# Five changes of order in a transformer and state-space kernel on one core

### What does this kernel compute?

```python
for i in range(2):                                   # first_block
    mod = cond @ ada_w[i] + ada_b[i]                 # six vectors: shift, scale, gate, twice
    h = rmsnorm(x, norm_mix[i]) * (1 + sc1) + sh1
    y = windowed_gqa(h, ...) if i == 0 else dilated_attention(h, ...)   # ends in o @ w_out
    x = x + g1 * y
    h = rmsnorm(x, norm_ffn[i]) * (1 + sc2) + sh2
    x = x + g2 * swiglu(h, ffn_w_in[i], ffn_w_out[i])
x = rmsnorm(x, final_norm)
# second_block: a second norm, then one projection into u, z and four conv parts
proj = rmsnorm(x, norm_gain) @ w_in
y_ssm = s5_mixer(u_ssm, ...) * silu(z_ssm)           # needs powers of a complex matrix A, and C
y_conv = b_conv * conv3(c_conv * h_conv) * silu(z_conv)
out = rmsnorm(x + concat(y_ssm, y_conv) @ w_out, final_norm_gain)
```

### Which lines change?

The changes 3 and 4 share the table of places; otherwise each stands by itself.

1. **Output groups beside the last mixed chunk.** PE runs chunks 0 to 2 of output groups 2 and 3 before chunk 3 of groups 0 and 1, which waits for the last mixed chunk. Since banks 4 and 5 were used by alpha turn 10, a wait `alpha_read` 11 is added ahead.
2. **Norm chain by chunk.** In `mix_norm` DVE does `keep_sums(1)`, `mix_deviation(1)`, `half_factor(2, 1)` each one `half_add` earlier; `tile_lows(("q0", 4))` comes after the first two normals; `mix_low` follows one more normal behind than before; and `keep_sums(0)`, `mix_deviation(0)`, `half_factor(2, 0)` stand behind later chunks. On ACT a Sqrt of one column is put ahead of `half_square(11)`.
3. **End of the second feed-forward stage.** Down product 6 goes to place 0 in place of 2. The first conv product goes to place 2 (new table `CONV_PLACES`) and the wait ahead of the conv products is for one more addition. The low part of `("conv", 0, 1)` moves from DVE to POOL, behind POOL's 20 load issues.
4. **Spread factors and C inside tiles.** The spread runs after 5 of the 8 chunks of conv product (1, 0), C after 4 of those of (1, 1); before, they ran after (1, 0) and after (0, 3). Products (1, 0) and (1, 2) change places with each other, 2 and 0.
5. **GpSimd lows.** The low parts of `("wo", 0, 0)` and `("wo", 0, 1)` move from DVE to POOL, in four halves of 512 columns, each behind `p_ready` 27 to 30, that is behind `normalised` of tiles 26 to 29. DVE's next tile low waits for them.

```diff
-LAST_PLACES = ((2, 3, 0, 2, 3, 0, 2, 3), (2, 3, 0, 1, 2, 3, 2, 3))
+LAST_PLACES = ((2, 3, 0, 2, 3, 0, 2, 3), (2, 3, 0, 1, 2, 3, 0, 3))
+CONV_PLACES = ((2, 1, 0, 3), (2, 1, 0, 3), (0, 1, 2, 3), (0, 1, 2, 3))
+POOL_LOWS = (("wo", 0, 0), ("wo", 0, 1))
...
-        use.add(("conv", j, w), w)
+        use.add(("conv", j, w), CONV_PLACES[j][w])
...
+            def half_tile_low(name, half, t):
+                whole, high, low = tile_parts(name)
+                cols = slice(HALF * half, HALF * half + HALF)
+                if half == 0:
+                    pool.wait_ge(tile_high, SPLITS.index(name) + 1)
+                    pool.wait_ge(tile_split, SPLITS.index(name))
+                pool.wait_ge(p_ready, t)
+                ins = nc.gpsimd.tensor_tensor(low[:, cols], whole[:, cols], as_f32(high[:, cols]), ALU.subtract)
+                if half == 1:
+                    ins.then_inc(tile_split, 1)
+            for n in range(4):
+                half_tile_low(POOL_LOWS[n // 2], n % 2, 27 + n)
             pool.wait_ge(o_read, 32)
...
+            tile_lows(("conv", 0, 1))
             pool.wait_ge(ssm_landed, 16 * SSM_LOADS)
...
-            for k in (2, 3):
-                early_o(0, k)
-                early_o(1, k)
-            for i in range(2, 9):
+            early_o(0, 2)
+            early_o(1, 2)
+            pe.wait_ge(alpha_read, 11)
+            for i in (2, 3):
+                wo_group(1, i, range(3))
+            for i in range(4):
+                early_o(i, 3)
+            for i in range(4, 9):
                 wo_group(1, i)
...
-                pe.wait_ge(down_added, DOWNS + KC * STEPS - 4)
+                pe.wait_ge(down_added, DOWNS + KC * STEPS - 3)
...
+                if (j, n) == (1, 0):
+                    project_around(("conv", j, n), 5, factor_spread)
+                elif (j, n) == (1, 1):
+                    project_around(("conv", j, n), 4, turn_c)
+                else:
+                    project_h(("conv", j, n))
...
-            for j in range(8, 12):
+            for j in range(8, 11):
                 half_square(j)
+            nc.scalar.activation(dev[:, 6, 0:1], ident[:, 0:1], ACT.Sqrt)
+            half_square(11)
             half_root(2, 1)
...
                 gain_of(2)
+                keep_sums(1)
                 half_add(11)
-                keep_sums(1)
+                mix_deviation(1)
                 half_add(12)
-                mix_deviation(1)
+                half_factor(2, 1)
                 half_add(13)
-                half_factor(2, 1)
                 half_add(14)
-                tile_lows(("q0", 4))
                 mix_normal(1, 0)
                 half_add(15)
+                mix_normal(1, 1)
                 mix_low(1, 0)
-                mix_normal(1, 1)
+                tile_lows(("q0", 4))
+                mix_normal(1, 2)
+                mix_low(1, 1)
                 keep_sums(0)
-                mix_low(1, 1)
-                mix_normal(1, 2)
+                mix_normal(1, 3)
+                mix_low(1, 2)
                 mix_deviation(0)
-                mix_low(1, 2)
-                mix_normal(1, 3)
+                mix_normal(1, 4)
+                mix_low(1, 3)
                 half_factor(2, 0)
-                mix_low(1, 3)
-                for k in range(4, KC):
+                for k in range(5, KC):
                     mix_normal(1, k)
-                    mix_low(1, k)
+                    mix_low(1, k - 1)
                 mix_normal(0, 0)
+                mix_low(1, KC - 1)
                 tile_lows(("q1", 4))
...
-                    if m == 1:
-                        tile_lows(("conv", 0, 1))
...
-                    if name:
+                    if name and name not in POOL_LOWS:
                         tile_lows(name)
```

More of the change, by code:

```diff
@@ L1078, in square, with tile_lows @@
                 after(nc.gpsimd.tensor_scalar(dst_im, st2, 2.0, None, ALU.mult))
+            def tile_lows(name):
+                whole, high, low = tile_parts(name)
+                pool.wait_ge(tile_high, SPLITS.index(name) + 1)
+                pool.wait_ge(tile_split, SPLITS.index(name))
+                nc.gpsimd.tensor_tensor(low, whole, as_f32(high), ALU.subtract).then_inc(tile_split, 1)
+            tile_lows(("conv", 0, 1))
             pool.wait_ge(ssm_landed, 16 * SSM_LOADS)
@@ L1732, in first_convs, with project_around, factor_spread, turn_c @@
                             mm.then_inc(ready, 1)
+            def project_around(name, before, between):
+                dst, ready = take(name)
+                high, low = tile_of(name, KC)
+                for chunks in (range(before), range(before, KC)):
+                    mm = split_products(dst, chunks, lambda k: high[:, k, :], lambda k: low[:, k, :], lambda k: hT_high[:, k, :],
+                                        lambda k: h_low_mix[:, k, :], None, chunks[0] == 0, chunks[-1] == KC - 1)
+                    if chunks[0] == 0:
+                        between()
+                mm.then_inc(ready, 1)
+            def factor_spread():
+                dst, ready = take(("r spread",))
+                pe.wait_ge(rstd_ready, RSTD_TURN[5])
+                for i in range(TB):
+                    mm = nc.tensor.matmul(dst[:, P * i:P * i + P], r_token[:, i:i + 1].to_broadcast([P, P]), ident[:, :], start=True, stop=True)
+                mm.then_inc(ready, 1)
+            def turn_c():
+                dst, ready = take(("c^T",))
+                pe.wait_ge(ssm_landed, 16 * SSM_LOADS)
+                for r in range(2):
+                    for n in range(2):
+                        mm = nc.tensor.transpose(dst[:, 256 * r + P * n:256 * r + P * n + P], c_raw[:, r, n, :], ident[:, :])
+                mm.then_inc(ready, 1)
             first_convs()
             for j, n in CONVS[2:]:
-                project_h(("conv", j, n))
+                if (j, n) == (1, 0):
[4 more added lines that the diff above has]
+                    project_h(("conv", j, n))
                 if (j, n) == (0, 2):
@@ L1743, in _ @@
                             mm = nc.tensor.matmul(dst[:, TB * a + i:TB * a + i + 1], sq[:, P * i:P * i + P], ones[:, :], start=True, stop=True)
[L1744 to L1757, removed]
                     mm.then_inc(ready, 1)
@@ L3005, in tile_lows @@
                 whole, high, low = tile_parts(name)
+                if name == ("wo", 0, len(POOL_LOWS)):
+                    dve.wait_ge(tile_split, SPLITS.index(name))
                 dve.wait_ge(tile_high, SPLITS.index(name) + 1)
@@ L3156, in _ @@
                 gained_low(k)
+            dve.wait_ge(tile_split, SPLITS.index(LAST_SPLITS[2]))
             tile_lows(LAST_SPLITS[2])
@@ L3217, in _ @@
                 else:
-                    nc.vector.tensor_tensor(conv_y, ready(("conv", j, 0)), r_squared, ALU.mult).then_inc(acc_free[0], 1)
+                    nc.vector.tensor_tensor(conv_y, ready(("conv", j, 0)), r_squared, ALU.mult).then_inc(free(("conv", j, 0)), 1)
                     tile_lows(LAST_SPLITS[4 * j + 3])
                     copied(("conv", j, 0))
-                nc.vector.tensor_tensor(conv_v[:, 2:2 + S], conv_y, ready(("conv", j, 1)), ALU.mult).then_inc(acc_free[1], 1)
+                nc.vector.tensor_tensor(conv_v[:, 2:2 + S], conv_y, ready(("conv", j, 1)), ALU.mult).then_inc(free(("conv", j, 1)), 1)
                 dve.wait_ge(conv_tap, j + 1)
@@ L3226, in _ @@
                     tile_lows(LAST_SPLITS[4 * j + 4])
-                nc.vector.tensor_tensor(conv_y, conv_y, ready(("conv", j, 2)), ALU.mult).then_inc(acc_free[2], 1)
+                nc.vector.tensor_tensor(conv_y, conv_y, ready(("conv", j, 2)), ALU.mult).then_inc(free(("conv", j, 2)), 1)
                 tile_lows(LAST_SPLITS[4 * j + 5])
```

### What did one profiled run look like?

One profiled execution on the slowest core, in us unless ns is written; L12 is line 12 of the kernel. 1 busy time (PEld: TensorE's weight loads), 2 busy tenths in 40 slices (PEclk: granted clock), 3 DMA queues, 4 the chain that ended last, 5 costly groups with the idle time before them and its releaser, 6 DMA issues.

```text
span 2650.0 us, 35701 instructions
## 1 busy us (share of the span) xinstructions
PE 2585.7 (98%) x12914; PEld 2069.2 (78%) x12914; DVE 1882.0 (71%) x3103; ACT 1019.3 (38%) x1839; POOL 306.7 (12%) x443
## 2 busy tenths in 40 slices
PE   6999899999999999999999999999999999999998
PEld 5666588888888888677777788888888877878987
DVE  6788857877777777745656787777777776433665
ACT  5445725433333332454445453333333332111233
POOL 2011001000000000201110200000000027961000
PEclk9999999999999999999999999999999999999999
DMA  6333231111111111223232111111111121113122
GB/s 240 112 135 124 92 104 56 55 53 55 51 51 51 55 52 48 84 81 98 94 112 89 48 44 49 51 55 55 51 49 54 55 84 64 48 48 58 33 96 80
DMA packets 172108, 193.11 MB, mean 73 GB/s; under 512 B 8128, under 2 KB 136352, under 8 KB 171584
## 3 DMA queue, kind: packets, MB, share of 16 engines
q1 hardware_dynamic: 159408, 147.45, 17.2%
q0 software_dynamic: 12592, 44.21, 5.5%
HBM read 177.86 MB, written 12.58 MB: 72 GB/s over the span
## 4 chain that ended last, share of the span: by engine, by line
PE 92%; DVE 4%; ACT 2%; issue 1%; DMA 1%; SPq 0%; POOL 0%; DVEq 0%; ACTq 0%
PE psum L1210 20%; PE psum L1534 17%; PE psum L1502 10%; PE psum L1504 10%; PE psum L1503 10%; PE psum L1284 5%; PE psum L1286 4%; PE psum L1285 4%; PE psum L1364 3%; PE psum L1392 3%; PE psum L1376 2%; PE psum L1807 1%; PE psum L1808 1%; PE psum L1806 1%; PE psum L1330 0%
## 5 line engine op out<-in xcount | busy, mean ns | idle before, releaser
L2689 DVE SCALAR_TENSOR_TENSOR xT<-psum,mod,xT 128x1024 f32<-128x1024 f32 x344 | 436.2, 1279 | 141.6 <-PE psum L1534 141.6
L1534 PE MATMUL psum<-hT_high,w_low 128*128 128x512 f32 x1280 | 342.5, 389 | 1.2 <-DVE xT L2689 1.1
L1534 PEld LDWEIGHTS psum<-hT_high,w_low 128*128 128x128 f32 x1280 | 240.0, 188 | 52.3 <-DVE xT L2689 1.9
L1210 PE MATMUL psum<-hT_high,w_low 128*128 128x512 f32 x928 | 262.4, 395 | 2.3 <-DVE arena L3203 2.1
L2030 ACT ACTIVATE w_high<-wpair 128x512 fp32r<-128x512 f32 x280 | 176.3, 632 | 215.4 <-DMA wpair<-in_ffn_w_in_dram 132.1
L1210 PEld LDWEIGHTS psum<-hT_high,w_low 128*128 128x128 f32 x928 | 174.7, 190 | 41.1 <-issue 2.5
L1284 PE MATMUL psum<-hT_high,w_low 128*128 128x512 f32 x480 | 202.9, 423 | 2.8 <-DVE h_low_mix L2569 1.7
L1534 PE MATMUL psum<-h_low,w_low 128*128 128x512 f32 x640 | 197.0, 389 | 0.0
L1286 PE MATMUL psum<-hT_high,w_low 128*128 128x512 f32 x480 | 188.5, 393 | 0.0
L1285 PE MATMUL psum<-h_low_mix,w_low 128*128 128x512 f32 x480 | 187.8, 391 | 0.0
L1502 PE MATMUL psum<-hT_high,w_high 128*128 128x512 f32 x480 | 186.7, 389 | 0.0
(11 more groups left out here) (398 smaller groups left out, 5215.2 us busy)
## 6 DMA issues: line engine op xcount, KB each, us to landing
wpair<-in_ffn_w_in_dram SPq DMA_DIRECT2D x176, 256.0 KB, 2.9
wpair<-in_ffn_w_out_dram SPq DMA_DIRECT2D x87, 256.0 KB, 2.7
wpair<-in_ada_tiles_dram POOLq DMA_DIRECT2D x20, 1024.0 KB, 5.3
wpair<-in_ada_tiles_dram POOLq DMA_DIRECT2D x32, 512.0 KB, 3.6
wpair<-in_w_in_dram SPq DMA_DIRECT2D x24, 512.0 KB, 3.8
wpair<-in_b_tiles_dram SPq DMA_DIRECT2D x18, 512.0 KB, 3.4
arena<-in_ada_tiles_dram SPq DMA_DIRECT2D x8, 1024.0 KB, 16.4
wpair<-in_a_tiles_dram SPq DMA_DIRECT2D x12, 512.0 KB, 4.3
```

The source lines that it names most:

```text
L1210: mm = nc.tensor.matmul(dst[:, HALF * a:HALF * a + HALF], w(k), src(k)[:, HALF * t:HALF * t + HALF], start=first and n == 0 and w is high ...
L1534: mm = nc.tensor.matmul(dst[:, HALF * t:HALF * t + HALF], w, src[:, t, :], start=n == 0, stop=n == 2)
L2689: nc.vector.scalar_tensor_tensor(xT[:, m, :], acc[m % 2] if src is None else src, mod[:, l, 40 + m:41 + m], xT[:, m, :], ALU.mult, ALU.add ...
```

### How long did it take before?

| | |
|---|---|
| runs (3) | 2653.63 us median, 2648.72 to 2655.14 |
| profiled execution, its own time | 2651.7 us |
| its span, first to last instruction | 2650.0 us |
| mean granted PE clock | 0.997 |
| busy share of the span | PE 98%, PEld 78%, DVE 71%, ACT 38%, POOL 12% |
| chain that ended last | PE 92%, DVE 4%, ACT 2%, issue 1%, DMA 1% |

### What did the forecast say?

PE was taken as the bound, so only its gaps and clock could give time. Terms 2.9 + 3.75 + 2.75 + 5.15 + 2.2 = 16.75, less 0.35 for POOL, gave 16.4: 2653.6 to 2637.2 us, range 2630 to 2646.

### Faster or slower?

Change in run time: -0.61%.

The changed kernel takes **2635.7 us** (median of 4 runs, 2634.7 to 2636.3), the kernel before 2653.2 beside it (4 runs, 2648.7 to 2655.1): ratio 0.9939, 95% interval 0.9927 to 0.9951, faster by 17.5 us. Forecast were 2637.2, range 2630 to 2646, and "faster by over 0.3%" with 0.88. The profiled execution took 2635.5 with a span of 2633.7. Before, these were 2651.7 and 2650.0, so 16.2 and 16.3 less, for a forecast of 16.4.

What follows compares the result with a forecast made beforehand.

Steps and rivals of the forecast that it cites:

- What bounds it: PE, busy 2585.7 of 2650.0 us; no matmul is removed, so only its gaps and clock can give time.
- Part 1: Before the last mixed chunk: 4.08 us of other matmuls fill the gap of 2.86, gaining 2.9 with its restart.
- margin of 0.7: Output groups: tile for groups 6 and 7 ready at 1487.3, group 6 starts at 1488.0, so its lateness costs nothing.
- Part 2: Norm: spread at 1088.45 instead of 1089.92, low parts ready before PE asks; gain 3.75, bounds 0.6 and 4.1.
- Part 3: Second feed-forward stage's end: no wait at product 6, 1.5 at product 7, full clock; gain 2.75, bounds 1.0 and 3.1.
- Part 4: Conv products: waits of 2.08 and 1.32 around spread and C go, plus 1.75; gain 5.15, bounds 3.4 and 5.3.
- Part 5: First attention: two tile lows leave DVE's chain, POOL's halves hardly slow PSUM reads; gain 2.2, bounds 0 and 2.3.
- The prediction's other sum, with 1.27 for each half: First attention, by the port rule alone with POOL always first: 2.27 less 4 x 1.27, a loss of 2.8.
- POOL's powers: Ahead of the z products: they end at 2366.04 while PE comes at 2365.6; 0.35 taken for this wait.
- Slower: Rival, chance 0.04: PE's dense stages lose clock; gain gone below 0.991, time 2664 at 0.987.
- all bounds at their best, 17.9: Whole kernel: 17.9 off the fastest earlier run, 2648.7, gives 2630.8, the lower end of the range.
- clock terms in parts 3 and 4: Low clock going at the second feed-forward stage's end (1.7) and in conv product (0, 3) (1.7, summed as 1.75).

Runs made afterwards that it cites:

- part 1 alone: The kernel before with only two output groups' first three chunks put ahead of the last mixed chunk: 2648.8 us, ratio 0.9982.
- experiment 4: The changed kernel with POOL's four half lows started when DVE has read the chunk's last scores: 2638.9 us, ratio 0.9958.
- experiments 2 and 3: The changed kernel with the factor spread behind conv product (1, 0) again, alone (2637.5 us) and with POOL's early powers signal (2637.1 us).
- experiment 12: The changed kernel with POOL's early signal, an earlier copy of sums, the last norm's one-column matmuls in two halves, spread behind seven chunks: 2632.7 us.
- experiment 1: The changed kernel with POOL signalling PE once the last power of C is computed, not behind phase tables and memset: 2633.6 us, ratio 0.9936.

### Why was the prediction right?

- **What bounds it:** right. No matmul was removed, and the gain is idle time, restarts and 3.2 of clock.
- **Part 1:** 2.9 forecast, 2.87 in the stage, but not as I had it. I gave the tile for groups 6 and 7 a margin of 0.7 and put its cost at nothing. Its high part starts at 1479.47, in the times of before 1485.56 (I said 1485.0), and its low part ends at 1481.79, 1487.88 in those times (1487.3). PE loads the first weights of group 6 right behind it, and the second of two matmuls comes 0.28 late (0.90 for two, 0.61 elsewhere):

```profile
1481.51 0.90 PE L1235 MATMUL psum<-hid_high,w_low 128*128 128x512 f32 x2
...
1481.90 0.19 PEld L1235 LDWEIGHTS psum<-hid_high,w_low 128*128 128x128 f32 x1 [0.44 <-issue]
```

All other traces with the whole change have this row too (0.76 to 0.96 for two); part 1 alone, where the low part ends at 1487.33, has not, and gains 3.15. So the margin was not there in the whole, and 0.28 was paid out of a gap that was worth more than the 2.9. What I put at nothing as well was the clock, on one row; four other traces show that row to be the exception, and part 1 alone gained 4.6 (its interval takes in 2.9).
- **Part 2:** 3.75, measured 3.79. Spread at 1088.35 in the times of before (1088.45), one gap of 1.42 (1.3), no low-part wait.
- **Part 3:** 2.75, measured 2.86; wait at product 7 1.35 (1.5), none at product 6. Its 1.7 for the clock holds only where the old gap brings the low clock, 3 of 5 traces: 2.3 in the medians.
- **Part 4:** 5.15, measured 5.4, with 0.5 of two restarts that I left out of the sum. Here too 1.6 of clock hang on the execution (5 of 7).
- **Part 5:** 2.2, measured 2.27. DVE's operations kept their length, but the bound below was too mild: I took 0.57 per half as the worst, experiment 4 shows 1.02. With POOL's start 2 us earlier, beside the small operations, the part is lost. The prediction's other sum, with 1.27 for each half, came nearer.
- **POOL's powers:** named as what is late next, right; 0.35 forecast, 0.87 measured. POOL's start moved with the stage (-8.42, as the stage's -8.38) and its end by 8.62: DVE's earlier sums freed 0.2, where I had hoped for 1 to 2. PE came 8.3 earlier than that stage (2.86 and 5.4), and I had 7.9.
- **Slower,** by the clock in dense stages: nothing of it, the mean granted clock went from 0.997 to 0.998.
- **The range:** "all bounds at their best, 17.9" is added up wrongly; the bounds that I state give 17.7 (2.9, 4.1, 3.1, 5.3, 2.3), so a lower end of 2631.0. The measured time lies far from it.

The sum was right in part because errors cancel. In before's profiled execution two of three large gaps carried the low clock, about the share of all traces (12 of 17), so the total of the clock terms in parts 3 and 4 (3.45) was that of three gaps at the mean (3 x 12/17 x 1.6 = 3.4), although no term alone was. And a load at the second feed-forward stage that lands late in some executions (a gap of 0.3 to 1.1 at the place of 1582.15, in 8 of 14 traces) took 0.58 here; it was in no term. Why it is late in some was not tried.

### What carries over to other kernels?

A gap of 2 to 3 us between 512-column matmuls costs itself and, in 12 of 17 cases here, 1.6 more for PE's clock; cut to 1.2 to 1.9 it cost only itself. Don't take that for a limit everywhere: among small matmuls gaps of 0.7 to 1.1 were followed by a low stretch in some traces. Don't price the clock from one execution. Work given to GpSimd was free beside DVE operations that read PSUM and cost 1.02 each time beside one with two SBUF inputs: the place of its start is the edit. When a signal for PE stands behind work that PE doesn't read, move the signal, not the work.

### What did the runs show of the hardware that I had not expected?

- The same gap on PE (2.08) was followed by granted 0.57 in one execution and 1.00 in another (experiments 2 and 3), by which the same work differs by 1.6 us.
- A DVE operation of 128x4 with two SBUF inputs takes 1.23 beside a POOL operation in place of 0.16 (experiment 4).
- 32 one-column matmuls without a break (3.63) are followed by 0.72 to 0.77 in 13 of 13 traces although PE is never idle; 16, a chunk and 16 more are not in the one trace that has them (experiment 12).
- 64 matmuls at the kernel's end take 7.2 in six traces and 8.55 to 8.85 in eight, the granted clock beside them 1.00 (experiment 1) and 0.82 and 0.81 (before and the changed kernel).
